# Moving the start of the seven-slot raw weight ring from unit 75 to unit 78

## The chip, the cores and the metric

The kernel runs on all 8 NeuronCores of one Trainium2 chip. Each core computes 256 of the 2048 tokens and reads all of the weights; the cores exchange nothing. The metric is the device time of one execution, in microseconds, of the slowest core.

## What is computed

One layer of a hybrid encoder block in float32, for one sequence of 2048 tokens with 2048 features and 16 meta tokens ahead of them:

```python
hn = rms_norm(h, norm_gain)
q, k, v, g_attn, u_pool, g_pool = split(hn @ w_in)
a = swa_sink_attention(rope(q), rope(k), v, attn_sinks)
p = multiscale_pool(u_pool, pool_w, pool_scale)
mix = concat([a * silu(g_attn), p * silu(g_pool)])
h = h + mix @ w_out
out = rms_norm(h, final_norm_gain)
```

The change touches only the last product, `mix @ w_out`, and the way in which its weights arrive.

## The kernel before

**Units.** The weights are cut into 102 units of 128 x 1024 float32 (512 KB), and SEQUENCE gives the one order in which every engine takes them: units 0 to 19 make queries, keys and values, 20 to 69 the gates, the pooled features and their small products, and 70 to 101 are the 32 units of `w_out`. AT_OUT is 70. Four groups of eight (70 to 77, 78 to 85, 86 to 93, 94 to 101) make the four blocks of 512 output columns; each unit holds two row blocks of 128.

**The way of a unit.** SyncE (SP) issues its load (`load`, L409). ScalarE (ACT) rounds it to the high half (`copy` in `split`, recorded as L545, into `wh` or `xw_h`). VectorE (DVE) subtracts to get the low half (`split`, L828, into `wl` or `xw_l`) and counts it in the semaphore `w_low`. TensorE (PE) waits for `w_low` to reach n + 1 and then runs the unit: in the output stage 12 matmuls of 512 columns (`parts`, L1151 to L1153), for two token tiles, two row blocks and three products of halves. Each engine's order is fixed by a loop over n, with `SPLITS_AT` saying how far ahead of PE's unit the splits are issued (three units at unit 70, rising to seven).

**Raw slots.** A unit lands in a raw slot, and its load waits until the slot's last unit has been split (`raw_freed_by`, on `w_low`). There are three slots of their own (`raw`, slots 0 to 2). The first 21 units use four more, which lie in `h`. Late units use four more again, which lie in `mixed`, the buffer that holds the gated attention and pool results until they are split into `mix_h` and `mix_l`. LATE is the first unit of that late ring of seven:

```python
def raw_slot(n):
    if n < EARLY:
        return n % EARLY_RING
    return n % RAW_RING if n < LATE else (n - LATE) % EARLY_RING
```

The first three late units take slots 0 to 2, so the first load into `mixed` is that of unit LATE + 3, and it alone waits until nobody reads `mixed` any more:

```python
if n == LATE + RAW_RING:
    sp.wait_ge(att_lo, TILES)
    sp.wait_ge(mix_lo, U_TILES)
sp.dma_start(raw_buf(n), weights[n]).then_inc(raw_in[raw_slot(n)], 16)
```

`att_lo` counts the two splits of the attention half (`attention_low`, L1038), `mix_lo` the eight splits of the pool half (`pool_mix_low`, L1018). SP issues loads strictly in the order of n, so a load that waits holds back all those behind it. Before the change LATE is 69 + 6 = 75: units 70 to 77 go through slots 0 to 2, and the load that waits for `mixed` is that of unit 78. The last `pool_mix_low` stands on DVE in the iteration n = 73, behind the splits of units 75 to 77.

**Split slots.** In the output stage the halves have eight slots (`wh`, `wl` four; `xw_h`, `xw_l` four), so ACT's split of unit n waits for PE to be done with unit n - 8 (`freed_by`). Units 70 to 73 and 78 to 81 are in `wh` and `wl`, 74 to 77 and 82 to 85 in `xw_h` and `xw_l`.

Of the kernel before, what the change touches and what calls it, by code (L numbers as in the profile page):

```python
# [97 lines left out]
AT_Q1, AT_OUT = AT["q", 1, PAIRED], AT["out", 0, 0]  # L98
# [12 lines left out]
RAW_RING, W_RING = 3, 4  # L111
# [19 lines left out]
    return n - LAST_SLOTS + 1  # L131


LATE = AT_OUT - AT_OUT % RAW_RING + 2 * RAW_RING


def raw_slot(n):
# [4 lines that stand above are left out]
# [9 lines left out]
def raw_freed_by(n):  # L151

    return max(m for m in range(n) if RAW_SLOTS[m] == RAW_SLOTS[n]) + 1
# [51 lines left out]
def build(nc, x_t, x_halo_t, x_own, weights, gain, sinks, pool_scale, fgain, rope_c, ident_c, mask_c, out):  # L205
    ctx = ExitStack()
    with ctx:
# [192 lines left out]
        def _(sp):  # L400
            def load(n):
                if n >= EARLY_RING:

                    sp.wait_ge(w_low, raw_freed_by(n))
                if n == LATE + RAW_RING:

# [1128 lines left out]
```

## Time and profile before

| what | value |
|---|---|
| time, median of 2 runs | 334.25 us (334.12 to 334.38) |
| time of the profiled execution | 333.64 us |
| span of its slowest core (core 5), first to last instruction | 331.9 us |
| spans of the eight cores | 326.4 to 331.9 us |
| PE busy on core 5 | 316.7 us (95%) |
| DVE, ACT, POOL busy on core 5 | 229.0, 194.2, 48.1 us |
| bytes read by core 5 | 62.10 MB |

The profiled execution's time lies 1.74 us above the span of its slowest core. A matmul's end is modelled, so PE's idle time before an instruction can be a few tenths of a us off, and the length of a whole stage is read from the starts of its first and its last matmul. All rows below are of core 5 unless they say otherwise, and times are us from the first instruction of the core.

### The profile page before, as it was taken

The numbers are of one execution on the slowest core, as the hardware profiler recorded it, in microseconds if no ns is written. First come the engines' busy times: TensorE is split into PE (matmuls) and PEld (weight loads), VectorE is DVE, ScalarE is ACT, GpSimd is POOL, SyncE is SP. The second block draws the span as 40 slices with busy tenths as digits, with TensorE's granted clock in tenths as the row PEclk, the third lists the DMA queues.
The fourth block names the chain that finished last, engine by engine and source line by source line (L and its number), as shares of the span: only waits on it lengthen the run. The fifth ranks groups of instructions, "written<-read, shape, count | busy, mean of one in ns | idle before, by whom it ended". The sixth has DMA issues, their size and how long they took to land. (4 is left out here: it accounts for less than half of the span.)

```text
span 331.9 us, 4964 instructions; the slowest of 8 cores (326.4 to 331.9 us)
## 1 busy us (share of the span) xinstructions
PE 316.7 (95%) x1854; PEld 279.1 (84%) x1854; DVE 229.0 (69%) x349; ACT 194.2 (59%) x367; POOL 48.1 (14%) x56
## 2 busy tenths in 40 slices
PE   6989999999999999999999999999997999999990
PEld 4878888888889899999999888888886788888890
DVE  1778956569999897677788749898762579754112
ACT  3688854982664748565747675973551568534122
POOL 0000222400000030511465320000000011301200
PEclk9999999999999999999999999999999999999998
DMA  7999799163768766554354335649745999930033
GB/s 187 285 341 341 275 357 339 56 201 117 171 211 234 202 205 185 175 144 126 128 180 139 127 128 150 197 161 237 254 145 153 294 329 299 326 121 0 0 128 126
DMA packets 20344, 64.52 MB, mean 194 GB/s; under 512 B 2784, under 2 KB 3552, under 8 KB 19936
## 3 DMA queue, kind: packets, MB, share of 16 engines
q1 hardware_dynamic: 20176, 64.19, 62.2%
q8 instruction: 15, 0.25, 0.3%
q14 instruction: 9, 0.07, 0.1%
q10 hardware_dynamic: 144, 0.01, 0.0%
HBM read 62.10 MB, written 2.10 MB: 193 GB/s over the span
## 5 line engine op out<-in xcount | busy, mean ns | idle before, releaser
L828 DVE TENSOR_TENSOR wl<-raw,wh 128x1024 fp32r<-128x1024 f32 x62 | 78.8, 1272 | 29.8 <-ACT wh L545 29.8
L1252 PE MATMUL ps<-act,wh 128*128 128x512 f32 x256 | 90.8, 397 | 0.2 <-DVE wl L828 0.2
L545 ACT ACTIVATE wh<-raw 128x1024 fp32r<-128x1024 f32 (+1 forms) x68 | 69.0, 1021 | 31.9 <-DMA raw<-in_weights 21.9
L1253 PE MATMUL ps<-act,wl 128*128 128x256 f32 x256 | 72.1, 281 | 0.0
L1252 PEld LDWEIGHTS ps<-act,wh 128*128 128x128 f32 x256 | 48.1, 188 | 11.1 <-DVE wl L828 0.4
L1253 PEld LDWEIGHTS ps<-act,wl 128*128 128x128 f32 x256 | 48.4, 189 | 0.1
L1151 PE MATMUL ps<-act,wl 128*128 128x258 f32 (+3 forms) x128 | 36.8, 288 | 0.0
L1153 PE MATMUL ps<-act,wh 128*128 128x258 f32 (+3 forms) x128 | 36.5, 285 | 0.0
L1152 PE MATMUL ps<-act,wh 128*128 128x258 f32 (+3 forms) x128 | 36.3, 284 | 0.0
L1151 PE MATMUL ps<-wh,mix_l 128*128 128x512 f32 (+1 forms) x72 | 26.5, 368 | 2.5 <-DVE wl L828 2.5
L1152 PE MATMUL ps<-wh,mix_h 128*128 128x512 f32 (+1 forms) x72 | 26.3, 366 | 0.0
L1151 PE MATMUL ps<-xw_h,mix_l 128*128 128x512 f32 (+1 forms) x72 | 26.3, 365 | 0.0
L1152 PE MATMUL ps<-xw_h,mix_h 128*128 128x512 f32 (+1 forms) x72 | 26.3, 365 | 0.0
L1153 PE MATMUL ps<-wl,mix_h 128*128 128x512 f32 (+1 forms) x72 | 26.3, 365 | 0.0
L1153 PE MATMUL ps<-xw_l,mix_h 128*128 128x512 f32 (+1 forms) x72 | 26.3, 365 | 0.0
L1152 PEld LDWEIGHTS ps<-act,wh 128*128 128x128 f32 x128 | 24.2, 189 | 0.0
L1151 PEld LDWEIGHTS ps<-act,wl 128*128 128x128 f32 x128 | 24.1, 188 | 0.0
L1153 PEld LDWEIGHTS ps<-act,wh 128*128 128x128 f32 x128 | 24.1, 188 | 0.0
L533 POOL TENSOR_TENSOR h<-h,fg 128x512 f32<-128x512 f32 x6 | 7.6, 1297 | 103.1 <-ACT h_squares L724 103.1
L828 DVE TENSOR_TENSOR wl<-mixed,wh 128x1024 fp32r<-128x1024 f32 x9 | 12.6, 1427 | 12.9 <-ACT wh L545 12.9
L1151 PEld LDWEIGHTS ps<-wh,mix_l 128*128 128x128 f32 x72 | 13.6, 188 | 5.3 <-DVE wl L828 3.0
L545 ACT ACTIVATE wh<-h 128x1024 fp32r<-128x1024 f32 (+1 forms) x13 | 12.9, 994 | 7.1 <-PE ps L1153 2.9
(184 smaller groups left out, 634.2 us busy)
## 6 DMA issues: line engine op xcount, KB each, us to landing
raw<-in_weights SPq DMA_DIRECT2D x72, 512.0 KB, 4.7
mixed<-in_weights SPq DMA_DIRECT2D x15, 512.0 KB, 8.9
h<-in_weights SPq DMA_DIRECT2D x11, 512.0 KB, 13.6
xt<-in_x_own SPq DMA_DIRECT2D x2, 1024.0 KB, 15.4
h<-in_x_own SPq DMA_DIRECT2D x4, 512.0 KB, 6.4
out<-h SPq DMA_DIRECT2D x8, 256.0 KB, 3.2
raw<-in_weights SPq DMA_DIRECT2D x6, 256.0 KB, 6.2
xt<-in_x_t SPq DMA_DIRECT2D x6, 256.0 KB, 14.0
```

The lines of the kernel that those rows point to most:

```text
L533: nc.gpsimd.tensor_tensor(h[:, t, ts(c, BANK)], h[:, t, ts(c, BANK)], fg[:, ts(c, BANK)], ALU.mult).then_inc(h_gain, 1)
L545: return nc.scalar.activation(dst, src, ACT.Copy, scale=scale)
L828: tt(split_slot(n, wl, xw_l), raw_buf(n), split_slot(n, wh, xw_h).bitcast(F32), ALU.subtract).then_inc(w_low, 1)
L1151: mm(out_ap, x_l, y_h, start=first, stop=False)
L1152: mm(out_ap, x_h, y_h, start=False, stop=False)
L1153: return mm(out_ap, x_h, y_l, start=False, stop=last)
L1252: mm(ps[:, bank, :], w_h, act[:, k, :, NEAR:COLS], start=k == 0, stop=False)
L1253: return mm(ps[:, bank, 0:TOK], w_l, act_h[:, k, NEAR:COLS], start=False, stop=k == KT - 1)
```

## The change

One constant: the late ring begins one turn of the three-slot ring later.

```diff
-LATE = AT_OUT - AT_OUT % RAW_RING + 2 * RAW_RING
+LATE = AT_OUT - AT_OUT % RAW_RING + 3 * RAW_RING
```

LATE becomes 78. Units 75 to 80 now go through slots 0 to 2 in turn, and unit 81 is the first in `mixed`, so its load has the wait for `att_lo` and `mix_lo`. Units 78, 79 and 80 wait for the splits of 75, 76 and 77 alone. From unit 85 on, a unit waits for the split of the one seven before it, as before.

On SP the loads stand around the wait as follows; `raw<-in_weights` is a load into slots 0 to 2, `mixed<-in_weights` one into the four slots in `mixed`, and [waits ...] names the semaphores.

```order
 L409 DMA raw<-in_weights 128x1024 [waits w_low] x33
 L446 DMA fg<-in_fgain 128x2048 [waits s_done]
-L409 DMA raw<-in_weights 128x1024 [waits w_low] x7
+L409 DMA raw<-in_weights 128x1024 [waits w_low] x10
 L409 DMA mixed<-in_weights 128x1024 [waits mix_lo,att_lo,w_low]
 L409 DMA mixed<-in_weights 128x1024 [waits w_low] x3
```

After the load of the final gain `fg`, which follows unit 70, seven loads (units 71 to 77) stood ahead of the one that waits for `mixed`; now ten do (units 71 to 80).

On DVE, at the same place, L1018 is the last `pool_mix_low` and L828 are the low halves of units 75 to 77 ahead of it and of 78 onward behind it.

```order
 L828 TENSOR_TENSOR xw_l<-raw,xw_h 128x1024 [waits w_high] x3
 L1018 TENSOR_TENSOR mix_l<-mixed,mix_h 128x256 [waits mix_hi]
-L828 TENSOR_TENSOR wl<-mixed,wh 128x1024 [waits w_high] x4
-L828 TENSOR_TENSOR xw_l<-raw,xw_h 128x1024 [waits w_high] x3
-L828 TENSOR_TENSOR xw_l<-mixed,xw_h 128x1024 [waits w_high]
+L828 TENSOR_TENSOR wl<-raw,wh 128x1024 [waits w_high] x3
+L828 TENSOR_TENSOR wl<-mixed,wh 128x1024 [waits w_high]
+L828 TENSOR_TENSOR xw_l<-mixed,xw_h 128x1024 [waits w_high] x3
+L828 TENSOR_TENSOR xw_l<-raw,xw_h 128x1024 [waits w_high]
```

No instruction of DVE changes its place; only the buffer that a split reads is another one. ACT's rows differ in the same way, and those of PE and POOL not at all.

## Rows read from the trace of the kernel before

**Rows 1.** Cores: span and mean granted TensorE clock, five of the eight.

```profile
core 1: 330.9 us, clock 0.995
core 2: 329.5 us, clock 0.993
...
core 4: 328.4 us, clock 0.995
core 5: 331.9 us, clock 0.995
core 6: 331.2 us, clock 0.995
```

**Rows 2.** PE timeline, only idle in output stage, cores 5, 1, 2, 6: start, duration, instruction [idle].

```profile
257.95 0.50 PE L1151 MATMUL ps<-wh,mix_l 128*128 128x512 f32 x1 [2.55 <-DVE wl L828]
...
256.96 0.50 PE L1151 MATMUL ps<-wh,mix_l 128*128 128x512 f32 x1 [2.42 <-DVE wl L828]
...
255.50 0.50 PE L1151 MATMUL ps<-wh,mix_l 128*128 128x512 f32 x1 [0.95 <-DVE wl L828]
...
257.37 0.50 PE L1151 MATMUL ps<-wh,mix_l 128*128 128x512 f32 x1 [1.85 <-DVE wl L828]
```

**Rows 3.** PE timeline, first and last matmul of the output stage: core 5, then core 0.

```profile
233.41 0.39 PE L1151 MATMUL ps<-wh,mix_l 128*128 128x512 f32 x1
...
323.87 0.28 PE L1153 MATMUL ps<-xw_l,mix_h 128*128 128x256 f32 x1
...
232.52 0.39 PE L1151 MATMUL ps<-wh,mix_l 128*128 128x512 f32 x1
...
320.08 0.28 PE L1153 MATMUL ps<-xw_l,mix_h 128*128 128x256 f32 x1
```

**Rows 4.** The chain of work that ended last, 243 to 258 us: start, duration, what.

```profile
243.05 4.40 DMA raw<-in_weights
247.48 1.07 ACT xw_h L545
248.57 1.22 DVE xw_l L828
249.79 0.35 DVE mix_l L1018
250.24 5.32 DMA mixed<-in_weights
255.58 1.06 ACT wh L545
256.67 1.24 DVE wl L828
```

**Rows 5.** Waits of SP's queue: for whom, us in total, times, longest.

```profile
SPq L408 <- DVE mix_l L1018: 6.8, 1, 6.8
```

**Rows 6.** DVE timeline: low halves of units 75 and 76, residual of the first column block.

```profile
243.61 1.22 DVE L828 TENSOR_TENSOR xw_l<-raw,xw_h 128x1024 fp32r<-128x1024 f32 x1
246.06 1.22 DVE L828 TENSOR_TENSOR xw_l<-raw,xw_h 128x1024 fp32r<-128x1024 f32 x1 [1.22 <-ACT xw_h L545]
...
270.59 1.28 DVE L1048 TENSOR_TENSOR h<-ps,h 128x512 f32<-128x512 f32 x2
```

**Rows 7.** Windows: PE, PEld, DVE, ACT, POOL busy, granted clock, DMA share, GB/s.

```profile
245.00:250.00 5.00, 5.00 (x23) 4.13 (x23) 2.66 (x3) 2.39 (x3) 0.00 (x0) 1.00 0.24 86
260.00:270.00 10.00, 10.00 (x46) 8.29 (x45) 6.69 (x6) 6.38 (x6) 0.00 (x0) 1.00 1.01 324
```

**Rows 8.** ACT timeline: high halves of units 79, 80 and 81, the burst's second to fourth.

```profile
257.50 1.06 ACT L545 ACTIVATE wh<-mixed 128x1024 fp32r<-128x1024 f32 x1 [0.87 <-DMA mixed<-in_weights]
260.83 1.06 ACT L545 ACTIVATE wh<-mixed 128x1024 fp32r<-128x1024 f32 x1 [2.27 <-DMA mixed<-in_weights]
262.06 1.06 ACT L545 ACTIVATE wh<-mixed 128x1024 fp32r<-128x1024 f32 x1 [0.17 <-DMA mixed<-in_weights]
```

**Rows 9.** Line L409 (SP's loads), 225 to 270 us: issue to landing.

```profile
DMA to landing us min/median/max: 3.7/8.8/12.5
```

## The prediction

> **What bounds the kernel now.** I read four views, in this order. First the cores, since the time is that of the slowest: core 5 takes 331.9 us, core 6 331.2, core 1 330.9, core 2 329.5 and core 4 328.4 [rows 1]. The spread of 3.5 us between core 5 and core 4 asks for a cause. Second, PE's timeline of the output stage. PE is the bound: it has one unit behind the other with a single gap, which stands on cores 5, 1, 2 and 6 at the first matmul of unit 78, with 2.55, 2.42, 0.95 and 1.85 us of idle time, ended by DVE's low half of that unit [rows 2]. The other four cores have no such row. Third, how much of the stage the gap is. Between its first and last matmul core 5 takes 323.87 - 233.41 = 90.46 us, and core 0, which has no gap, 320.08 - 232.52 = 87.56 [rows 3]. So the gap costs core 5 2.90 us, 0.35 more than the idle time shows, because the matmul ahead of it has a modelled end and the one behind it starts slowly (0.50 us). Fourth, the chain that ended last, for who makes the gap [rows 4]: the load of unit 77 (243.05, 4.40 us), its high half, its low half (248.57), then the last split of the pool half (249.79, ends 250.13), and only then the load of unit 78, issued at 250.24 and 5.32 us under way, its high half at 255.58 and its low half at 256.67. SP's own waits say the same: it stood 6.8 us at the wait for `mix_lo` [rows 5]. In that time its DMA engines were nearly empty: from 245 to 250 us they were 24% busy, at 86 GB/s, where the same engines move 324 GB/s a little later [rows 7].
>
> **The change, part by part.** It moves a wait on SP from unit 78 to unit 81. It adds and removes no instruction on PE, DVE, ACT or POOL and no byte of load, so every term is a matter of when a load is issued. When PE would take unit 78 without a gap follows from core 0's pace: 87.56 / 32 = 2.74 us a unit on average, so unit 78, the ninth, is due at 233.41 + 8 x 2.74 = 255.3, unit 79 at 258.0, 80 at 260.8, 81 at 263.5, 82 at 266.2. From landing to the low half's end it takes the high and the low half in a row: 256.67 + 1.24 - 255.56 = 2.35 us [rows 4].
>
> Units 78, 79 and 80 are loaded earlier. Unit 78 waits for the low half of unit 75, which ends at 243.61 + 1.22 = 244.83, so it is issued 5.4 us earlier than now; unit 79 for that of 76, which ends at 247.28 [rows 6]; unit 80 for that of 77, at 249.79 [rows 4]. How long such a load takes is not shown for this place, so I bound it by the nearest rows: 4.40 us is what unit 77 took with the queue as empty as it will be, 5.32 us what unit 78 took after the queue had run dry [rows 4]. I take the longer one. Unit 78 then lands at 250.2 and is ready at 252.5 against 255.3 due: 2.8 us to spare. Unit 79 lands at 252.6, ready at 255.0: 3.0 to spare. Unit 80 lands at 255.1, ready at 257.5: 3.3 to spare. The shorter one would leave 0.9 us more each.
>
> Unit 81 now has the wait, which still ends at 250.13, since the splits that stand ahead of it on DVE are those of units 75 to 77 and no more. Its price moves to a place where it is covered: PE has three more units in hand, 8.2 us of work. Unit 81 is the second of a burst that starts with unit 80 at 249.8, as unit 79 was second in the burst of before, and ACT took that one at 257.50; ready 2.3 us later, at 259.8, against 263.5. Units 82 and 83 are third and fourth, which ACT took at 260.83 and 262.06 [rows 8]: ready at 263.2 and 264.4, against 266.2 and 269.0. The least room of them all is 2.8 us for unit 78 and 3.0 for unit 82. Behind the waiting load stand only later loads of the same queue, whose units are due later still. If that cover were gone, PE would wait at unit 81 or 82 in place of 78.
>
> What is late next: the first column block's residual, which DVE runs behind the splits up to unit 85 and which frees the banks of the third block, ended at 271.87 before [rows 6]; that block begins with unit 86, due at 255.3 + 21.9 = 277.2, so 5.3 us are left even if the residual doesn't come forward. Nothing else on the path is touched, and PE's clock is granted in full on both sides of the gap (1.00, its 2.4 GHz level [rows 7]); the gap cost no clock that could be won.
>
> Where a load would meet others: 78 to 80 run in a stretch that carried 86 GB/s, and three units in five us are 1.57 MB, or 315 GB/s, so the engines come to 401 GB/s if all of it fell in there. They don't fit whole, but unit 80 only starts at its end; without it the sum is 296 GB/s, under the 324 that are carried later [rows 7]. The Trainium skill, in HBM Reference (section Specifications), says that the two cores of a pair share their memory's bandwidth and that each gets about 358 GB/s when both stream. The row with 324 GB/s, taken while every core loads, agrees. By that rule an estimate for 512 KB is 1.5 us of transfer, so even a neighbour that streams in full leaves the sum as it is.
>
> **The sum.** Core 5: 331.9 - 2.90 = 329.0. Core 6: 331.2 - 1.85 - 0.35 = 329.0. Core 1: 330.9 - 2.77 = 328.1, core 2: 329.5 - 1.30 = 328.2, core 4 stays at 328.4. The slowest comes to 329.0, that is 2.9 us less, and the profiled execution's 333.64 us become 330.7. Its time lies 0.6 us under the median of the timed runs, 334.25, and that is what the result is held against, so I put the forecast at 334.25 - 2.9 = 331.4 us, 0.9% less. A measurement of this kernel can tell about 2% from no change, so this counts as within that bound.
>
> **Rivals.** A: the gap shrinks and doesn't go. The early loads take longer than the 5.32 us that I allow, because several cores load at the same moment, or unit 82 is late. For it: landing takes 8.8 us in the median and up to 12.5 on this line [rows 9]. Against it: those are loads of bursts, which stand in line behind three or six others, and 78 stands behind 77 alone. With 7 to 9.5 us to landing, unit 78 would be ready between 254.2 and 256.7, a gap of up to 1.4 us, so a time of up to 332.8.
>
> B, on the other side: the loads that are brought forward get in one another's way and the gap grows. The place is unit 78; it decides from 10.7 us to landing, where 244.83 + 10.7 + 2.35 reaches 257.9, PE's start of before. At the longest landing seen, 12.5 us [rows 9], unit 78 is ready at 259.7, 1.8 us later than now, so 336.0. Against it speaks the idle queue of 245 to 250 us.
>
> C: another core sets the time. If the four cores without a gap are late in other executions, or the gap of the slowest one is small there, less is won: nothing from the gap, 334.2. Against it: the three slowest cores are the three with the largest gaps. In the other direction the win ends at core 4, 331.9 - 328.4 = 3.5 us, so 330.7.
>
> D: the change doesn't do what it says, since the load of 78 stays behind something else on SP. SP is in order, and ahead of it stands only the load of 77, issued at 243.05 [rows 4]; nothing speaks for this. It would give 334.2.
>
> **How the numbers follow.** Forecast, gap gone: 0.80, between 330.5 and 332.2. A: 0.10, 332.2 to 333.2. B: 0.03, 334.3 to 336. C and D: 0.07, 332.5 to 334.3. The range goes from 330.3, a little below the 330.7 at which core 4 takes over, since two executions of before differ by 0.3 us, to 333.4, where A is in and most of C, and B is left out. Faster by over 2% would be 327.6 or less, below what core 4 allows: 0.01. Slower by over 2%, 340.9 or more, is beyond B's price: 0.01. Within 2%: 0.98.
>
> **What would show it.** Right: PE on core 5 has no idle row at unit 78 and none from 79 to 85, its output stage takes 87.6 us, SP issues unit 78 near 244.8 and unit 81 near 250.2, and the spans of the cores that had the gap come down to those that had none. The first-stage times up to 233 us should be as they were. Wrong: an idle row at units 78 to 82, a load of unit 78 that takes over 8 us, DVE's last split of the pool half later than 250.1, or a slowest core that never had the gap.

## The result and the profile after

The changed kernel takes 331.92 us (median of 16 runs, all but one between 331.25 and 332.87) against 334.38 for the kernel before (15 runs). The ratio is 0.9925, 95% interval 0.9903 to 0.9946, so 1.8 to 3.2 us less; the forecast was 331.4 us, 2.9 less. Executions with one die at a lower clock than the other are left out of every ratio here.

In the profiled execution the gap at unit 78 is gone from every core: no core has an idle row of PE in its output stage. The cores now read as follows (span and mean granted clock, as [rows 1]).

```profile
core 0: 328.9 us, clock 0.995
core 1: 326.5 us, clock 0.995
core 2: 328.4 us, clock 0.996
core 3: 326.6 us, clock 0.991
core 4: 330.2 us, clock 0.989
core 5: 330.4 us, clock 0.989
core 6: 329.0 us, clock 0.993
core 7: 326.7 us, clock 0.993
```

PE's timeline, first and last matmul of the output stage on core 5 and then core 0, answers to [rows 3].

```profile
233.14 0.39 PE L1151 MATMUL ps<-wh,mix_l 128*128 128x512 f32 x1
...
320.89 0.28 PE L1153 MATMUL ps<-xw_l,mix_h 128*128 128x256 f32 x1
...
233.32 0.39 PE L1151 MATMUL ps<-wh,mix_l 128*128 128x512 f32 x1
...
320.88 0.28 PE L1153 MATMUL ps<-xw_l,mix_h 128*128 128x256 f32 x1
```

Core 5's stage takes 87.75 us where it took 90.46, and core 0's 87.56 as before. SP's timeline on core 5 shows the cause (start, duration, instruction): units 78 and 79 are issued at 244.34 and 247.08, and 81, the first into `mixed`, at 250.30. DVE's last split of the pool half ends at 249.73 + 0.42 = 250.15; it ended at 250.13 before [rows 4].

```profile
244.34 0.33 SPq L409 DMA_DIRECT2D raw<-in_weights  x1
...
247.08 0.33 SPq L409 DMA_DIRECT2D raw<-in_weights  x1
...
250.30 2.44 SPq L409 DMA_DIRECT2D mixed<-in_weights  x4
```

DVE's timeline there gives the last split of the pool half and the low halves of units 78 to 82 (start, duration, instruction, idle before it).

```profile
249.73 0.42 DVE L1018 TENSOR_TENSOR mix_l<-mixed,mix_h 128x256 fp32r<-128x256 f32 x1
250.38 1.23 DVE L828 TENSOR_TENSOR wl<-raw,wh 128x1024 fp32r<-128x1024 f32 x1 [0.24 <-ACT wh L545]
253.92 1.22 DVE L828 TENSOR_TENSOR wl<-raw,wh 128x1024 fp32r<-128x1024 f32 x1 [2.32 <-ACT wh L545]
255.67 1.23 DVE L828 TENSOR_TENSOR wl<-raw,wh 128x1024 fp32r<-128x1024 f32 x1 [0.53 <-ACT wh L545]
257.89 1.23 DVE L828 TENSOR_TENSOR wl<-mixed,wh 128x1024 fp32r<-128x1024 f32 x1 [0.99 <-ACT wh L545]
260.19 1.22 DVE L828 TENSOR_TENSOR xw_l<-mixed,xw_h 128x1024 fp32r<-128x1024 f32 x1 [1.08 <-ACT xw_h L545]
```

With PE's 2.74 us a unit from 233.14 on, units 78 to 82 are due at 255.0, 257.8, 260.5, 263.2 and 266.0. They are ready at 251.6, 255.1, 256.9, 259.1 and 261.4, so 2.6 us or more are left at each. The stretch that was nearly empty is now used: the window 245 to 250 us carries 281 GB/s where it carried 86 [rows 7], with the clock at 1.00 (columns as there).

```profile
245.00:250.00 5.00, 5.00 (x24) 4.14 (x23) 2.64 (x3) 2.88 (x4) 0.00 (x0) 1.00 0.79 281
```

**Where some of it went.** Core 5's span fell by 1.5 us only, 331.9 to 330.4. Its stage gave 2.71 and its start 0.27, but from the last matmul's start to the end of the span it now takes 330.4 - 320.89 = 9.5 us, where it took 331.9 - 323.87 = 8.0 [rows 1, 3]. The wait of SP's queue for the last store is the place (for whom, us in total, times, longest; core 5 before, then after). Core 4, which now ends 0.6 us ahead of core 5, waits 4.9 us there, where it waited 3.0.

```profile
SPq L207 <- DMA out<-h: 3.0, 1, 3.0
...
SPq L207 <- DMA out<-h: 4.5, 1, 4.5
```

### The profile page after: what moved, and what is told of

Read it like the earlier page. It is cut to its first block and busy times, and to the rows that moved or that the text cites. A ratio compares the mean times of both kernels' runs of the same rounds, so it can differ in the third digit from the quotient of the medians.

```text
span 330.4 us, 4964 instructions; the slowest of 8 cores (326.5 to 330.4 us)
## 1 busy us (share of the span) xinstructions
PE 318.2 (96%) x1854; PEld 280.4 (85%) x1854; DVE 229.4 (69%) x349; ACT 194.1 (59%) x367; POOL 48.1 (15%) x56
## 5 line engine op out<-in xcount | busy, mean ns | idle before, releaser
L828 DVE TENSOR_TENSOR wl<-raw,wh 128x1024 fp32r<-128x1024 f32 x65 | 84.2, 1298 | 33.1 <-ACT wh L545 33.0
L545 ACT ACTIVATE wh<-raw 128x1024 fp32r<-128x1024 f32 (+1 forms) x71 | 72.0, 1022 | 31.5 <-DMA raw<-in_weights 24.0
L828 DVE TENSOR_TENSOR xw_l<-raw,xw_h 128x1024 fp32r<-128x1024 f32 x10 | 12.2, 1223 | 8.6 <-ACT xw_h L545 8.5
L828 DVE TENSOR_TENSOR wl<-h,wh 128x1024 fp32r<-128x1024 f32 x11 | 13.4, 1224 | 6.6 <-ACT wh L545 6.6
```

Of the source, the lines that this page charges most:

```text
L545: return nc.scalar.activation(dst, src, ACT.Copy, scale=scale)
L828: tt(split_slot(n, wl, xw_l), raw_buf(n), split_slot(n, wh, xw_h).bitcast(F32), ALU.subtract).then_inc(w_low, 1)
```

## The experiments

The theory: the change moves one wait of SP from a unit that PE needs at once to one that it needs 8 us later, and that is all. Rivals: the raw slots count, more loads ahead of the wait count, or the wait is not the cause. Four kernels ran on one chip, where the kernel before took 333.75 us in the median; two more on another, where it took 335.74.

**1. The slots of after, the wait back at unit 78.**

```diff
-                if n == LATE + RAW_RING:
+                if n == LATE:
```

> The kernel after, with its slots, but SP's wait for the last splits of the mix stands at unit 78 again in place of 81. Theory (the place of the wait is all that the change does): the gap at unit 78 is back, 1 to 3 us on the late cores and none on the early ones, the load of unit 78 is issued at about 250, time 334 to 334.5, ratio to before 0.997 to 1.003. Rival (which raw slot a unit lands in matters, since loads into the mix buffer are slower): units 78 to 80 land sooner in slots 0 to 2, gap under 1 us, time about 332, ratio 0.9925.

Ratio to before 1.0022 (0.9989 to 1.0054): the win is gone. In the profiled execution five of the eight cores have the gap back at unit 78, at least one in each pair of neighbours: core 3 with 2.40 us and core 6 with 0.51, and cores 1, 4 and 5 as PE's timeline shows here. Cores 0, 2 and 7 have none.

```profile
255.47 0.50 PE L1151 MATMUL ps<-wh,mix_l 128*128 128x512 f32 x1 [0.97 <-DVE wl L828]
...
256.31 0.79 PE L1151 MATMUL ps<-wh,mix_l 128*128 128x512 f32 x1 [2.48 <-DVE wl L828]
...
253.83 0.50 PE L1151 MATMUL ps<-wh,mix_l 128*128 128x512 f32 x1 [0.22 <-DVE wl L828]
```

Unit 78 lands in slot 0 here and not in `mixed`, and it is as late. From issue to ACT's start its load took 4.9 and 5.1 us on cores 4 and 1 and 3.2 and 3.3 on cores 0 and 5; into `mixed` it took 5.0 to 6.0 and 3.1 to 3.5 before. So the place of the wait is what counts, and not the slot.

**2. The wait at unit 79.**

```diff
-                if n == LATE + RAW_RING:
+                if n == LATE + 1:
```

> The kernel after, with the wait at unit 79. Theory: unit 79 is issued at about 250.2, ready 5.3 + 2.35 us later at 257.9, due 258.0 on the latest core: no gap or at most 0.3 us, time 331.9 to 332.2, ratio 0.992 to 0.994. Rival (the win needs all three early loads, the stream behind the wait is what was late): a gap of 1 us or more at units 79 to 82, time 333 or more, ratio over 0.996.

Ratio 0.994 (0.9911 to 0.997). One core of eight has an idle row, at unit 79 and 0.21 us long (PE's timeline of core 4).

```profile
257.10 0.50 PE L1151 MATMUL ps<-wh,mix_l 128*128 128x512 f32 x1 [0.21 <-DVE wl L828]
```

One unit's distance buys nearly all of it in this execution, and 79 is the first place that is enough. Three early loads are more than the win needs.

**3. The late ring from unit 81, the wait at 84.**

```diff
-LATE = AT_OUT - AT_OUT % RAW_RING + 3 * RAW_RING
+LATE = AT_OUT - AT_OUT % RAW_RING + 4 * RAW_RING
```

> The late ring starts another three units later, at 81, so the wait stands at unit 84. Theory: nothing more to win, since no gap is left; unit 81 waits for 78's low half (251.6) and is ready by 259.3 against 263.5, 82 and 83 likewise with some 3 us to spare: time 331.9, ratio 0.990 to 0.995. Rival (three slots are too few for the output stage): gaps of 0.5 to 2 us at units 81 to 83, time 332.5 to 334, ratio over 0.995.

Ratio 0.9943 (0.9906 to 0.9981), and no idle row at units 78 to 101 on any core. Within these intervals nothing more is won and nothing is lost: three slots still feed units 78 to 83 in time.

**4. The kernel before, with the wait left where it is and ended earlier.** The last split of the pool half stands ahead of the low half of unit 77 on DVE.

```diff
+                if n == GATE_END[GATES - 1] + 4:
+                    pool_mix_low(GATES - 1)
                 for m in SPLITS_AT[n]:
                     split(m)
...
-                    if j >= A_TILES and n == GATE_END[j] + 4:
+                    if A_TILES <= j < GATES - 1 and n == GATE_END[j] + 4:
                         pool_mix_low(j)
```

> The kernel before, with the wait left at unit 78, but the last split of the pool half (L1018) stands ahead of the low half of unit 77 on DVE. Theory: the wait ends at about 247.7 in place of 250.1, unit 78 is ready at 255.4 against 255.3 due, so the gap shrinks from 2.9 to 0.1 to 0.5 us and the time falls to 332 to 332.5, ratio 0.992 to 0.996. Rival (SP's wait for the mix is not what holds unit 78, the splits of 75 to 77 or the memory are): gap and time as before, ratio 0.998 to 1.002.

Ratio 0.9939 (0.9905 to 0.9973). DVE's timeline of core 5 shows the split ahead of unit 77's low half, and SP's the load of unit 78 straight behind it.

```profile
245.12 0.42 DVE L1018 TENSOR_TENSOR mix_l<-mixed,mix_h 128x256 fp32r<-128x256 f32 x1
245.62 1.23 DVE L828 TENSOR_TENSOR xw_l<-raw,xw_h 128x1024 fp32r<-128x1024 f32 x1
```

```profile
245.65 2.97 SPq L409 DMA_DIRECT2D mixed<-in_weights  x4
```

The wait ends at 245.5, earlier than the 247.7 expected, because unit 76's low half, which still stands ahead of the split, was itself done 2.1 us sooner than in the profiled execution of before. That core's stage begins at 232.39, so unit 78 is due at 254.3. It was ready at 253.0, and no core has an idle row. LATE is 75 here, as before; the win comes all the same. Much the same 2 us are had from either end of the wait, so the wait was the cause.

**5. One load under way at first.** The kernel before, with one line more in SP's loop, where m is unit 78:

```diff
+                if n == LATE + RAW_RING + 1:
+                    m = LATE + RAW_RING
+                    sp.wait_ge(raw_in[raw_slot(m)], 16 * (raw_use(m) + (raw_slot(m) >= FIRST)))
                 sp.dma_start(raw_buf(n), weights[n]).then_inc(raw_in[raw_slot(n)], 16)
```

> The kernel before, but SP issues unit 79 and all behind it only when unit 78 has landed, so each core has one load under way at first and not a burst of seven. It asks why unit 78 took 5.0 to 5.9 us from issue to ACT's start on one core of each pair (1, 2, 5, 6) and 3.1 to 3.5 on the other (0, 3, 4, 7), which had issued its burst 1.4 to 2.7 us earlier. Theory (the partner's burst stands ahead at the pair's shared memory): the later core's unit 78 takes 3.2 to 4.2 us, and the gap at unit 78 falls to 0.5 to 1.5 us on the later cores; unit 79 comes later by that, so the time lies between 332.5 and 334.5. Rival (it is the core's own queue after standing idle): still 5 us or more on one core of each pair, gap as before or longer, time 334 to 336.

Unit 78 took 3.2 to 3.5 us on all eight cores, on the later core of a pair as on the earlier one. (Each core's times count from its own first instruction, so earlier and later hold only as far as the two cores start together.) On core 4, which is 3.3 us behind core 5, it was issued at 251.43 and turned by ACT at 254.93 (ACT's timeline, units 78 and 79).

```profile
254.93 1.06 ACT L548 ACTIVATE wh<-mixed 128x1024 fp32r<-128x1024 f32 x1 [5.20 <-DMA mixed<-in_weights]
259.34 1.06 ACT L548 ACTIVATE wh<-mixed 128x1024 fp32r<-128x1024 f32 x1 [3.34 <-DMA mixed<-in_weights]
```

So a queue that has stood idle is not what costs the 2 us; a burst is. In before and in experiment 4 the earlier core of each pair had a burst of its own behind unit 78 too and took 3.1 to 3.5, which points to the partner's burst. No run shows that by itself: in this kernel the partner's burst starts 0.2 to 1.1 us behind the later core's load of unit 78, where it stood 0.4 to 2.7 us ahead, and the later core's own burst is gone as well.

The time was guessed too low: ratio 1.0032 (1.0004 to 1.0061). The gap moved on to unit 79, which now had to wait for 78's landing: seven cores have an idle row there (0.22 to 2.12 us), and cores 4 and 7 one at 78 too, shown for core 4 in PE's timeline. The two slowest cores, 0 and 7, also lost 2.0 and 1.5 us behind the gap at a lower clock.

```profile
257.31 0.50 PE L1154 MATMUL ps<-wh,mix_l 128*128 128x512 f32 x1 [0.82 <-DVE wl L831]
...
261.71 0.50 PE L1154 MATMUL ps<-wh,mix_l 128*128 128x512 f32 x1 [1.39 <-DVE wl L831]
```

**6. The change and the early split together.** The diff of the change and that of experiment 4 in one kernel.

> The kernel after and the early last split of the pool half together: the wait at unit 81 and ended near 247.7. Theory: no gap was left to close, so nothing is added: ratio to before 0.990 to 0.995, time as the kernel after (331.9 on its chip). Rival (the stream of loads behind the wait is still late somewhere, or the spread of the cores hangs on it): faster than the kernel after, ratio under 0.989.

Ratio 0.9917 (0.9883 to 0.995), no different from the change alone. One core has an idle row of 0.47 us at unit 70, none at 78 to 85. Nothing was left to close there. The profiled execution took 335.0 us because core 7 came to its output stage at 237.56, over 3 us behind every other core and ahead of anything that these edits touch.

## Why the prediction held, step by step

**The bound and its cause held.** The gap was the difference between the late cores and the early ones, and SP's wait for `mix_lo` made it. Experiments 1 and 4 show that from both sides.

**The dates of the loads held.** Unit 78 was ready at 251.6 where 252.5 was worked out, 80 at 256.9 where 257.5, 81 at 259.1 where 259.8, 82 at 261.4 where 263.2. Unit 79 came at 255.1 where 255.0 was given: its load took 5.7 us from issue (247.08) to ACT's start at 252.83, more than the 5.32 taken as the longer bound. The 3.0 us to spare covered that.

**The size was a little off.** 2.46 us between the medians, 2.9 forecast. The profiled execution gained only 1.49 us (333.64 to 332.15), so that the medians came so near is in part luck. The term of the stage was right (2.71 for 2.90, and a gap of zero in the profiled execution). What the sum left out is the end: from the last matmul on core 5 took 1.5 us longer, and core 4 now ends with it. Core 4 was put down to stay at 328.4 and came to 330.2: its stage took 87.56 us as before, but 9.9 us followed its last matmul where it had been 8.0. I read the same in six profiled executions, before, after and experiments 2, 4, 5 and 6, in 24 pairs of neighbours (0 and 1, 2 and 3, ...); each core's times count from its own first instruction. Where the last matmuls of a pair lie 1.6 us or more apart (16 pairs), 7.9 to 8.5 us follow until the end, and 8.9 on one core; where they lie 0.3 to 1.2 us apart (8 pairs), 8.5 to 10.0. Taking away the gap of the later core brings the two together. That the pair's stores hold one another up is argued from this, and no kernel here separates them.

**One reason was wrong.** The prediction put down the 5.32 us of unit 78's load to a queue that had run dry, and held contention, rival A, for unlikely. Experiment 5 has the same dry queue and 3.2 to 3.5 us on every core, so that reason falls. The runs point to the other core's burst, issued ahead, for the extra 2 us, though none has it without a burst of the core's own. If so, half of rival A's mechanism was at work before the change and made two thirds of core 5's gap; the early loads of the changed kernel were no shorter (4.9 us for unit 78 and 5.7 for unit 79), and had the room. The Trainium skill (HBM Reference, Specifications and Latency) says that the two cores of a pair share a domain's bandwidth, and gives 0.2 us for an access on average and 2 us at high load. The 1.3 to 2.8 us between the later and the earlier core of a pair agree with that in size, but no run here tells a longer access from loads that stand in line; the transfer time at 358 GB/s, by which the prediction weighed this page, left them out.

**That the gap cost no clock** was so in the profiled execution of before and is not so in general. In experiment 1 the gap of core 4 was followed by a stretch at half clock, its 1.2 GHz level; these windows of that core hold the gap, what follows and the recovery (columns as in [rows 7]).

```profile
253.00:256.00 3.00, 0.83 (x4) 0.36 (x2) 0.97 (x1) 1.06 (x1) 0.00 (x0) 0.98 0.97 270
256.00:258.00 2.00, 1.69 (x4) 1.41 (x5) 0.29 (x2) 1.06 (x1) 0.00 (x0) 0.50 1.03 297
258.00:260.00 2.00, 2.00 (x7) 1.59 (x7) 1.84 (x2) 1.19 (x2) 0.00 (x0) 0.67 1.02 272
260.00:262.00 2.00, 2.00 (x11) 1.63 (x10) 1.61 (x2) 1.41 (x2) 0.00 (x0) 1.00 0.94 336
```

Its stage took 323.62 - 231.90 = 91.72 us, 4.16 above an undisturbed one: 2.48 + 0.35 for the gap, and 1.3 for the clock behind it. It was so in experiment 5 too, on its two slowest cores. Core 0's gap of 2.00 us at unit 79 ended at 261.36, and what followed was this (columns as above).

```profile
262.00:264.00 2.00, 2.00 (x7) 1.56 (x6) 1.11 (x2) 1.06 (x1) 0.00 (x0) 0.56 0.95 240
264.00:266.00 2.00, 2.00 (x7) 1.56 (x6) 1.29 (x2) 1.06 (x1) 0.00 (x0) 0.58 1.02 277
266.00:268.00 2.00, 2.00 (x10) 1.61 (x10) 0.96 (x1) 1.06 (x1) 0.00 (x0) 1.00 1.13 299
```

That stage took 326.21 - 234.30 = 91.91 us, 4.35 above an undisturbed one: 2.00 + 0.35 for the gap and 2.0 for the clock. Core 5's gap of 2.55 us before left the clock at 1.00. So a gap of 2 to 2.5 us sometimes costs half as much again, or nearly double. Whether such stretches are part of the 2.46 us between the medians is not shown.

## What to carry to other kernels

In an in-order load queue, a wait for a buffer to come free belongs at a load late enough to bear it: ask for each load when its consumer needs it, and let those that have room carry the wait. Here one unit's distance was enough, three were safe, and six won nothing more. When the slowest cores get faster, look at what they then do at the same moment as their neighbours.

## What was not expected of the hardware

The same 512 KB load took 3.1 to 3.5 us to ACT's start on the earlier core of a pair and 4.7 to 6.0 on the later one, in each of the eight pairs of before and of experiment 4, and 3.2 to 3.5 on all when a core began with one load in place of a burst of seven. From its last matmul to its end a core took up to 2 us longer when its neighbour's last matmul lay within 1.2 us of its own. A gap of 2.00 us on PE was followed by some 4 us at a granted clock of 0.56 to 0.58, while one of 2.55 us left it at 1.00.
